# Latent keys of two heads in the two column halves of a bank, sliding heads alternating between row halves, and an own bank for retention head 3

### What is the reference?

```python
# per layer, q/k/v already projected; 256 tokens in two blocks of 128
# retention, 4 heads of 64
scores = einsum('bnihd,bnjhd->bnhij', qc, kc) * decay_in
# sliding window, 6 query heads of 64, 2 key heads (3 query heads share one)
s = einsum('bnihgd,bnjhd->bnhgij', qb, kwin) * d ** -0.5      # mask, sinks, softmax, @ v
# latent attention, 6 heads
q  = (rms_norm(c_q, q_norm_w) @ w_uq).reshape(B, S, H, 96)     # 64 plain + 32 rotary
kv = (rms_norm(c_kv, kv_norm_w) @ w_ukv).reshape(B, S, H, 128)  # 64 of the key, 64 of the value
k  = concatenate([k_nope, k_pe], -1)                           # rotary part shared by the heads
s  = einsum('bihd,bjhd->bhij', q_blk, k) * scale               # mask, softmax, @ v
```

### Which lines change?

- Sliding scores: wide (128x256) and narrow (128x128) products go out in an order that alternates between the row halves; two neighbours that could run together write different banks. One wait on TensorE's own product is left, ahead of head 3. VectorE adds the masks in the banks' new order (0, 2, 1), and the narrow scores lie three heads to a bank.
- Latent keys: the second head of a pair is written to rows 64 to 127 of the same 256 columns of its bank. ScalarE copies the even heads, VectorE the odd ones (rows 64 to 127 to rows 0 to 63), ahead of the sliding normalisation.
- Retention head 3 has bank 2 in place of bank 5, which head 0 uses.

```diff
-    ("ret_s0", 5), ("ret_s1", 4), ("ret_s2", 0), ("ret_s3", 5),
+    ("ret_s0", 5), ("ret_s1", 4), ("ret_s2", 0), ("ret_s3", 2),
...
                 for n in range(3):
                     act.wait_ge(*full(f"mla_k{n}", l))
-                    nc.scalar.copy(mla_kT[0:NOPE, 2 * n:2 * n + 2, :], bank(f"mla_k{n}")[0:NOPE, :]).then_inc(*took(f"mla_k{n}"))
+                    act.wait_ge(odd_keys, l * 3 + n + 1)
+                    nc.scalar.copy(mla_kT[0:NOPE, 2 * n, :], bank(f"mla_k{n}")[0:NOPE, 0:SEQ]).then_inc(*took(f"mla_k{n}"))
...
+            def sliding_scores(l):
+                def keys_and_queries(h):
+                    rows = slice((h // 3) * HD, (h // 3 + 1) * HD)
+                    return swa_kT[rows, :], swa_qT[rows, h % 3, :]
+                def second(h):
+                    kT, qT = keys_and_queries(h)
+                    return nc.tensor.matmul(tile_of(f"swa_s1_{h // 2}", h % 2), qT[:, P:2 * P], kT, start=True, stop=True)
+                def first(h):
+                    kT, qT = keys_and_queries(h)
+                    return nc.tensor.matmul(tile_of(f"swa_s0_{h // 3}", h % 3, P), qT[:, 0:P], kT[:, 0:P], start=True, stop=True)
+                for job in ("swa_s1_0", "swa_s1_2"):
+                    pe.wait_ge(*free(job, l))
+                second(0)
+                second(4)
+                second(1).then_inc(*made("swa_s1_0"))
+                second(5).then_inc(*made("swa_s1_2"))
+                pe.wait_ge(*free("swa_s1_1", l))
+                second(2).then_inc(rows_turned, 1)
+                for job in ("swa_s0_0", "swa_s0_1"):
+                    pe.wait_ge(*free(job, l))
+                first(3)
+                first(0)
+                first(4)
+                first(1)
+                first(5).then_inc(*made("swa_s0_1"))
+                first(2).then_inc(*made("swa_s0_0"))
+                pe.wait_ge(rows_turned, l + 1)
+                second(3).then_inc(*made("swa_s1_1"))
...
                     for h in (2 * n, 2 * n + 1):
-                        ins = product(tile_of(f"mla_k{n}", h % 2)[0:NOPE], [
+                        ins = product(tile_of(f"mla_k{n}", 0)[(h % 2) * HD:(h % 2 + 1) * HD], [
                             (w_ukv[:, c, h * P:h * P + NOPE], lat_n[:, 3 + c, :]) for c in range(2)])
...
             def softmax_scores(name, l, p1, p0, mask):
-                for n in range(3):
+                for n in (0, 2, 1) if name == "swa" else range(3):
...
-                for n, (h0, k) in enumerate(((0, 4), (4, 2))):
+                for n, (h0, k) in enumerate(((0, 3), (3, 3)) if name == "swa" else ((0, 4), (4, 2))):
...
+                for n in range(3):
+                    dve.wait_ge(*full(f"mla_k{n}", l))
+                    v.tensor_copy(mla_kT[0:NOPE, 2 * n + 1, :], bank(f"mla_k{n}")[NOPE:P, 0:SEQ]).then_inc(odd_keys, 1)
                 softmax_norm("swa", l, link, swa_p1, swa_p0)
```

More of the change, by code:

```diff
@@ L534, in build @@
         lat_squared, kr_turned = sem("lat_squared"), sem("kr_turned")
-        rows_turned = sem("rows_turned")
+        rows_turned, odd_keys = sem("rows_turned"), sem("odd_keys")
         rstd_ready = sem("rstd_ready")
@@ L1370, in key_major_scores, with latent_scores @@
                 return nc.tensor.matmul(dst[:, 2 * P:3 * P], kT[:, P:2 * P], qT[:, P:2 * P], start=True, stop=True)
-            def scores(name, kq, l):
+            def latent_scores(l):
                 for n in range(3):
-                    job = f"{name}_s1_{n}"
+                    job = f"mla_s1_{n}"
                     pe.wait_ge(*free(job, l))
                     for h in (2 * n, 2 * n + 1):
[L1378 to L1383, removed]
+                        ins = nc.tensor.matmul(tile_of(job, h % 2), mla_qT[:, h, P:2 * P], mla_kT[:, h, :], start=True, stop=True)
@@ L1384, in scores @@
                     ins.then_inc(*made(job))
                 for n, heads in enumerate((range(4), range(4, 6))):
-                    job = f"{name}_s0_{n}"
+                    job = f"mla_s0_{n}"
                     pe.wait_ge(*free(job, l))
                     for h in heads:
[L1389 to L1393, removed]
@@ L1394, in scores @@
-                    ins.then_inc(*made(job))
+                        ins = nc.tensor.matmul(tile_of(job, h % 4, P), mla_qT[:, h, 0:P], mla_kT[:, h, 0:P], start=True, stop=True)
+                    ins.then_inc(*made(job))
+            def sliding_scores(l):
[26 more added lines that the diff above has]
+                second(3).then_inc(*made("swa_s1_1"))
@@ L1485, in _ @@
                                  start=True, stop=True).then_inc(*made("mla_kr"))
-                scores("swa", lambda h: (swa_kT[(h // 3) * HD:(h // 3 + 1) * HD, :],
-                                         swa_qT[(h // 3) * HD:(h // 3 + 1) * HD, h % 3, :]), l)
+                sliding_scores(l)
                 pe.wait_ge(wup_in, (l + 1) * 16)
@@ L1512, in _ @@
                 pe.wait_ge(*read("mla_kr", l))
-                scores("mla", lambda h: (mla_kT[:, h, :], mla_qT[:, h, :]), l)
+                latent_scores(l)
                 pe.wait_ge(ret_roped, (l + 1) * 2)
```

### Where does the old version spend its time?

How to read it: one execution, slowest core, us unless ns; L and a number is a source line. 1 busy time by engine, 2 the same in 40 slices (tenths; PEclk the granted TensorE clock), 3 DMA queues, 4 the chain that set the end, 5 groups by cost and what they waited for, 6 DMA issues and landing times.

```text
span 966.3 us, 13960 instructions
## 1 busy us (share of the span) xinstructions
PE 940.0 (97%) x5666; PEld 792.1 (82%) x5666; DVE 546.5 (57%) x748; ACT 466.8 (48%) x658; POOL 136.4 (14%) x93
## 2 busy tenths in 40 slices
PE   6999999999999999999899999998999999999998
PEld 6997778777788799877787778877999489999997
DVE  3205767433898541356754448968488445555554
ACT  3344635333687345264363347666486443343331
POOL 4460700000000035438000000000023000000000
PEclk9999999999999999999999999999999999999999
DMA  9832007977796454501197779962403806455531
GB/s 302 298 109 112 1 5 260 358 293 284 287 375 271 136 181 157 219 1 13 51 399 291 261 272 388 390 255 88 159 16 133 303 20 242 174 185 201 200 109 43
DMA packets 97142, 189.44 MB, mean 196 GB/s; under 512 B 8352, under 2 KB 37168, under 8 KB 96960
## 3 DMA queue, kind: packets, MB, share of 16 engines
q1 hardware_dynamic: 95296, 183.97, 52.1%
q0 software_dynamic: 1504, 2.73, 1.2%
q10 hardware_dynamic: 288, 1.98, 0.6%
HBM read 187.62 MB, written 1.05 MB: 195 GB/s over the span
## 4 chain that ended last, share of the span: by engine, by line
PE 91%; DVE 3%; DMA 2%; ACT 2%; issue 1%; SPq 0%; POOL 0%; DVEq 0%; ACTq 0%
PE bank L1281 76%; PE bank L1690 3%; PE bank L1720 2%; DMA WE<-in_exp_w_gate_up 1%; PE bank L1383 1%; DVE X L1961 1%; PE bank L1704 1%; DMA WE<-in_w_in 1%; PE bank L1365 1%; PE bank L1335 1%; ACT XTH L1141 1%; PE bank L1369 1%; DVE X L1979 1%; PE bank L1393 1%; DVE WA L1973 1%
## 5 line engine op out<-in xcount | busy, mean ns | idle before, releaser
L2162 DVE TENSOR_TENSOR BL<-WE,BH 128x2048 fp32r<-128x2048 f32 x72 | 163.3, 2289 | 41.5 <-ACT BH L938 41.5
L938 ACT CAST BH<-WE 128x2048 fp32r<-128x2048 f32 x72 | 136.5, 1913 | 31.9 <-PE bank L1281 18.1
L769 POOL TENSOR_TENSOR QL<-WE,QH 128x1024 fp32r<-128x1024 f32 (+3 forms) x22 | 55.7, 2547 | 274.9 <-ACT QH L913 220.8
L1281 PE MATMUL bank<-BH,XSA 128*128 128x512 f32 x256 | 82.3, 393 | 0.1
L1281 PE MATMUL bank<-BH,XSB 128*128 128x512 f32 x256 | 81.7, 390 | 0.0
L1281 PE MATMUL bank<-XTH,WL 128*128 128x256 f32 x248 | 70.2, 283 | 0.0
L1281 PE MATMUL bank<-XTL,WH 128*128 128x256 f32 x248 | 70.2, 283 | 0.0
L1281 PE MATMUL bank<-XTH,WH 128*128 128x256 f32 x248 | 70.1, 283 | 0.0
L1281 PE MATMUL bank<-XTH,QH 128*128 128x256 f32 x208 | 59.6, 287 | 0.0
L1281 PE MATMUL bank<-XTH,QL 128*128 128x256 f32 x208 | 59.1, 284 | 0.0
L1281 PE MATMUL bank<-XTL,QH 128*128 128x256 f32 x208 | 59.1, 284 | 0.0
(11 more groups left out here) (392 smaller groups left out, 2431.5 us busy)
## 6 DMA issues: line engine op xcount, KB each, us to landing
WE<-in_exp_w_gate_up SPq DMA_DIRECT2D x64, 1024.0 KB, 9.7
WE<-in_exp_w_down SPq DMA_DIRECT2D x32, 1024.0 KB, 7.9
WE<-in_w_in SPq DMA_DIRECT2D x9, 2048.0 KB, 8.1
WE<-in_w_up SPq DMA_DIRECT2D x16, 1024.0 KB, 5.2
WE<-in_w_down SPq DMA_DIRECT2D x16, 1024.0 KB, 5.8
WE<-in_w_out SPq DMA_DIRECT2D x8, 1024.0 KB, 11.7
WE<-in_w_in SPq DMA_DIRECT2D x6, 1024.0 KB, 8.3
WE<-in_w_in SPq DMA_DIRECT2D x6, 512.0 KB, 8.1
```

Source lines behind the costliest of these rows:

```text
L769: ins = nc.gpsimd.tensor_tensor(as_raw(QL[u % 3][:, rows, cols], raw), raw, as_raw(QH[u % 3][:, rows, cols].bitcast(F32), raw), ALU.subtract)
L938: nc.scalar.copy(BH[pair_of(b)][:, :], raw[b % N_RAW]).then_inc(blk_high[pair_of(b)], 1)
L1281: ins = nc.tensor.matmul(dst, lhsT, rhs, start=first and n == 0, stop=last and n == len(pairs) - 1)
L2162: v.tensor_tensor(BL[pair_of(b)][:, :], raw[b % N_RAW], BH[pair_of(b)][:, :].bitcast(F32), ALU.subtract).then_inc(blk_low[pair_of(b)], 1)
```

### How long did it take before?

| what | value |
|---|---|
| median of three runs | 967.68 us |
| span of the profiled execution | 966.3 us |
| TensorE matmul busy | 940.0 us (97%) |
| VectorE busy | 546.5 us (57%) |
| ScalarE busy | 466.8 us (48%) |
| share of TensorE in the chain that ended last | 91% |
| granted TensorE clock, all 40 slices | 9 tenths or more |

### Faster or slower?

Run time went down by 0.92%.

| | before | after |
|---|---|---|
| median | 968.78 us (4 runs) | 959.90 us (4 runs) |
| span of the profiled execution | 966.3 us | 956.4 us |
| TensorE matmul busy | 940.0 us | 931.6 us |
| VectorE / ScalarE busy | 546.5 / 466.8 us | 549.2 / 465.2 us |

The kernel is 8.9 us faster: ratio 0.9908, 95% interval 0.9894 to 0.9923.

What follows compares the result with a forecast made beforehand. TensorE work ahead of the first latent score was taken to set the end, until VectorE becomes the limit. Terms of 2.6, 1.9 and 1.0 make 5.5 us, taken as 5.4; two layers give 10.8: 956.9 us, range 954.0 to 961.0.

Steps and rivals of the forecast that it cites:

- Keys in pairs: about 2.6 us less.: Latent keys in each layer: 24 key records, 5.39 us one after the other, would take about 2.6 us less in pairs.
- Sliding scores 1.9 less.: Sliding scores in each layer: products two at a time would take about 2.3 us where they took 4.17, 1.9 less.
- Retention 1.0 less.: Retention scores in each layer: head 3 runs beside head 2 without waiting for head 0's bank, 2.4 us becoming about 1.4.
- VectorE becomes the limit and gives up its 4.45 us of idle time.: Ahead of the first latent mask: VectorE, free at 92.4, loses 4.45 us idle and most of a microsecond behind it.
- the terms' sum of 5.5: Attention in one layer: savings on keys, sliding scores and retention together, 5.5 us, of which 5.4 was taken.
- The new VectorE copies fall into idle time.: Latent keys: the three new VectorE copies would fall into time in which it waited for queries and exponentials.
- What follows moves along.: After attention: everything that follows, expert weights included, starts when the attention's results are there and moves along.

### Why was the prediction right, and where it was too high?

The forecast was 956.9 us, 10.8 us off in two layers, in a range of 954.0 to 961.0; 959.9 was measured, 8.9 us off. The main cause is that TensorE now runs pairs of products in two halves of its array, in a stretch where nothing but TensorE set the pace. The keys' 24 records on 64 columns take 2.86 us where they took 5.39. With the same layout and copies, but the products of one column half issued ahead of those of the other, 1.74 us of the layer's gain were lost; with the old key layout 2.55. The term that was mis-sized most is the retention's: 1.0 us in a layer forecast, 0.25 measured.

- "Keys in pairs: about 2.6 us less." Right: 2.55 in a layer when only the keys were undone. The evidence ahead of the run was the sliding values, two heads of 64 columns whose wide and narrow products started 0.65 us apart in pairs. From the first key to the first value this case has 5.32 us side by side and 2.79 in two column halves, 1.9 times. The Trainium skill, "TensorEngine Tiling (Array Packing)", section Theoretical Speedup, gives up to twice the speed where a dimension is 64 or less; the trace agrees.
- "Sliding scores 1.9 less." The mechanism was right, the size a little off: 4.17 became 2.58 us, 1.59 less, which undoing that part alone gave back. I reckoned 2.3 us for the new order. The sum left out that the product of the rotary key part (line 1510, at 73.57 us) takes rows 64 to 127 while the first sliding product runs in rows 0 to 63: the pairs take 2.06 us, to 75.64. From there the last product, head 3's, stands alone, and 0.52 us pass to the first latent query.
- "Retention 1.0 less." This is the term that failed. Heads 2 and 3 do run together now, their wide products in one group of four at 94.38 where head 3 alone had waited for head 0's bank. But the next thing TensorE does, the first sliding transpose, writes the bank that held head 1's scores, and VectorE reads that no sooner: its four multiplications start 0.96 us after the first retention score, as before (0.95), and take 1.95 us (before 2.12). TensorE waits 0.35 us, and the weights of the second transpose, which goes to the bank of head 2, wait another 0.15. Behind these, the transposes are paced by the copies that empty their two banks, as before. What is left is 0.25 us in a layer, measured by putting head 3 back into its old bank. The step forgot to ask who reads the bank that the freed engine writes next.
- "VectorE becomes the limit and gives up its 4.45 us of idle time." Near, but not the limit: the idle time went, since its normalisation ends just as the first latent scores arrive, 0.38 us from the start of its last piece to the first mask, and it still waits 0.17 us for the third bank of scores. I had set VectorE's end, 92.4 us, against the start of the first latent score; but the first mask came 1.06 us behind that start before (95.77 in the line below, and 96.83), so that the forecast itself made it near a tie. The first latent score came 4.13 us earlier, counted from the first sliding score. Of the 5.4 us forecast for a layer 4.37 came; of the terms' sum of 5.5, the retention is 0.75 short, the sliding scores 0.31 and the keys 0.05.

```profile
95.77 2.75 PE L1383 MATMUL bank<-AC 128*128 128x256 f32 x12
```

- "The new VectorE copies fall into idle time." True for the time: the third one held the sliding normalisation for about 0.3 us (87.37 us, with the exponentials done at 87.0), but the latent scores were not there sooner, so nothing behind it moved. The copies do tie VectorE's normalisation to TensorE's last key: with the sliding scores in their old order it ended 1.59 us later, as the keys did.
- "What follows moves along." True from the first output product to the landing of the first layer's expert weights that the chain waits for: 57.24 us before, 57.23 after. In the second layer the load of the expert weights came into the chain. From that layer's first output product to ScalarE's cast of the second block of expert weights it is 57.18 us before and 57.82 after, and to the end of the execution 0.82 us more than before. Other single profiles, with parts undone, show 0.5 to 1.3 more to the end than before, so how much of this is the change is not settled.

The measured 8.9 us agree with twice 4.37, with or without those 0.82 us, within the interval (ratios of 0.9894 to 0.9923 on 968.78 us are 7.5 to 10.3 us less).

### What carries over to other kernels?

Where a product fills only 64 rows or 64 columns of the array and TensorE is the engine that ends last, look in the trace for a place where two such products already run side by side, and price the change from its start-to-start time: here this gave 2.6 us against 2.55 measured. Then follow each freed stretch to the next bank that TensorE writes, and ask who reads it and when: a stretch that ends at another engine's read is worth only what that engine gains, here 0.25 us of 1.0. Order counts as much as layout: the same tiles, issued one half after the other, gave back 1.74 of 2.55 us.

### What did the runs show of the hardware?

A product of one half of TensorE's array can start ahead of a product of the other half that was issued before it. The program issues a retention head's wide product, its narrow one, and then the next head's wide one; the trace starts four wide records, two heads', at 93.62 to 93.96 us and the first narrow record at 94.16. The keys issued one half after the other show it too: both products of head 1 ran beside the two of head 4, the first of each starting at 87.81 and 87.80 us; 0.81 us are saved where starts in the program's order would leave one pair of 0.43 us. The Trainium skill, "TensorE: Matmul & The Clock Gate", section Part 3: Packing small matmuls — row/col tiling, calls matmuls strict in their order in start and end. The starts in this trace differ, and the trace decides.

Two products in different column halves may write the same columns of one bank at once: the key pairs do, on different rows of the bank, in 2.79 us where 5.32 were needed. The Trainium skill, "TensorEngine Tiling (Array Packing)", section Gotcha 1: PSUM Pressure, says that tiles in different rows can't use one bank at the same time. The sliding order keeps to that with two banks, and no run here tried it otherwise.
